# Moving half of a projection's weight splits and three kinds of recurrence operation to GpSimd, and a sigmoid's inverse from ScalarE to VectorE

### Which function is being tuned?

```python
def hgrn2_mixer(h, w_in, lower_bound, g_norm, w_out):
    q, f_logit, i, gate = jnp.split(h @ w_in, 4, axis=-1)   # 1024 columns each, 8 heads of 128
    ...
def hgrn2_recurrence(q, f_logit, v, lb):                    # chunks of 64 tokens
    q = q * (dk ** -0.5)
    log_f = jnp.logaddexp(jnp.log(lb), jnp.log1p(-lb) + jax.nn.log_sigmoid(f_logit))
    k = -jnp.expm1(log_f)
    cum = jnp.cumsum(log_f, axis=2)
    ref = cum[:, :, HGRN_CHUNK // 2:HGRN_CHUNK // 2 + 1]
    last = cum[:, :, -1:]
    a = jnp.einsum('bnthd,bnshd->bnhts', q * jnp.exp(cum - ref), k * jnp.exp(ref - cum))
    ...
    q_in = q * jnp.exp(cum)
    k_out = k * jnp.exp(last - cum)
```

### What does the change do?

The odd quarters' low parts move from VectorE to GpSimd, and so do "left" (last - cum), "k_out" and "k_in". The sigmoid of the forget gate is no longer exp(-ln(1 + e)) on ScalarE: that engine makes e alone, and VectorE adds 1 and takes the reciprocal. The second half's query products come one step earlier, and the waits and counts follow.

```diff
-LOW_POOL = {"att": 0, "mix0": 12, "rec": 20, "mix1": 20}
+LOW_POOL = {"att": 0, "mix0": 12, "rec": 20, "mix1": 36}
@@ split_low
-            on_dve = stage == "kv" or stage == "rec"
+            on_dve = stage == "kv" or stage == "rec" and r % 2 == 0
@@ GpSimd
-            pool.wait_ge(s["rec_cum"], 2)
+            def left(hh):
+                sl = slice(4 * hh, 4 * hh + 4)
+                cum = rB[:, sl, :].rearrange("p h (c i) -> p (h c) i", i=CH)
+                pool.wait_ge(s["rec_cum"], hh + 1)
+                pool.tensor_tensor(rD[:, sl, :].rearrange("p h (c i) -> p (h c) i", i=CH),
+                                   cum[:, :, CH - 1:CH].broadcast_to([P, 4 * NCH, CH]), cum, ALU.subtract)\
+                    .then_inc(s["rec_left"], 1)
+
+            def k_out(hh):
+                sl = slice(4 * hh, 4 * hh + 4)
+                pool.wait_ge(s["rec_exps"], 4 * hh + 4)
+                pool.tensor_tensor(rD[:, sl, :], rD[:, sl, :], rA[:, sl, :], ALU.mult)\
+                    .then_inc(s["rec_kout"], 1)
+
+            def k_in(hh):
+                sl = slice(4 * hh, 4 * hh + 4)
+                pool.tensor_tensor(r2[:, sl, :], r2[:, sl, :], rA[:, sl, :], ALU.mult)\
+                    .then_inc(s["rec_kin"], 1)
+
+            split_low(pool, BASE_REC, 1, "rec")
+            split_low(pool, BASE_REC, 3, "rec")
+
+            for m in range(16):
+                if 2 * m + 5 < REC_QUARTERS:
+                    split_low(pool, BASE_REC, 2 * m + 5, "rec")
+                if m in (4, 6):
+                    left(m // 2 - 2)
+                if m in (7, 9):
+                    k_out((m - 7) // 2)
+                if m in (8, 10):
+                    k_in((m - 8) // 2)
@@ ScalarE, f_exp
-                v = rA[:, 2 * m:2 * m + 2, :]
-                act.activation(v, bank(4 + m).rearrange("p (a t) -> p a t", a=2), ACT.Exp).then_inc(s["rec_f_exp"], 1)
-                act.wait_ge(s["rec_f_exp"], m + 1)
-                link(act.activation(v, v, ACT.Ln, bias=1.0))
-                act.activation(v, v, ACT.Exp, scale=-1.0).then_inc(s["rec_f"], 1)
+                act.activation(rA[:, 2 * m:2 * m + 2, :], bank(4 + m).rearrange("p (a t) -> p a t", a=2), ACT.Exp)\
+                    .then_inc(s["rec_f"], 1)
@@ VectorE, ahead of the steps
-                    for r in (1, 2, 3):
-                        split_low(dve, BASE_REC, r, "rec")
+                    split_low(dve, BASE_REC, 2, "rec")
@@ VectorE, key
                 dve.wait_ge(s["rec_f"], m + 1)
+                link(dve.tensor_scalar(v, v, 1.0, None, ALU.add))
+                link(dve.reciprocal(v, v))
                 dve.tensor_tensor(v, v, spread(lbt[:, 0, 2 * m:2 * m + 2], 2, T), ALU.mult)\
                     .then_inc(s["rec_key"], 1)
@@ VectorE, the steps (left, k_out and k_in are gone)
             for m in range(16):
-                for r in (2 * m + 4, 2 * m + 5):
-                    if r < REC_QUARTERS:
-                        split_low(dve, BASE_REC, r, "rec")
+                if 2 * m + 4 < REC_QUARTERS:
+                    split_low(dve, BASE_REC, 2 * m + 4, "rec")
...
-                if m in (8, 11):
-                    queries((m - 8) // 3)
+                    queries((m - 8) // 2)
@@ TensorE, the first eight steps
-                    pe.wait_ge(s["w_low_dve"], LOW_DVE["rec"] + r + 1)
+                    if i:
+                        pe.wait_ge(s["w_low_pool"], LOW_POOL["rec"] + m + 1)
+                    else:
+                        pe.wait_ge(s["w_low_dve"], LOW_DVE["rec"] + m + 1)
@@ TensorE, the last eight steps
-                pe.wait_ge(s["w_low_dve"], LOW_DVE["rec"] + 2 * m + 2)
+                pe.wait_ge(s["w_low_dve"], LOW_DVE["rec"] + m + 1)
+                pe.wait_ge(s["w_low_pool"], LOW_POOL["rec"] + m + 1)
```

More of the change, by code:

```diff
@@ L1463, in cumulate @@
                     .then_inc(s["rec_rel"], 1)
[L1465 to L1483, removed]
             def queries(hh):
@@ L1518, in _ @@
                     cumulate(m // 2 - 2)
-                    left(m // 2 - 2)
-                if m in (7, 9):
-                    k_out((m - 7) // 2)
                 if m in (8, 10):
-                    k_in((m - 8) // 2)
-                if m in (8, 11):
-                    queries((m - 8) // 3)
+                    queries((m - 8) // 2)
                 if m >= 12:
@@ L2064, in _ @@
                 if m == 8:
-                    pe.wait_ge(s["rec_f_exp"], 4)
+                    pe.wait_ge(s["rec_f"], 4)
                 if m >= 12:
                     pe.wait_ge(s["rec_v"], m - 11)
-                pe.wait_ge(s["w_low_dve"], LOW_DVE["rec"] + 2 * m + 2)
+                pe.wait_ge(s["w_low_dve"], LOW_DVE["rec"] + m + 1)
+                pe.wait_ge(s["w_low_pool"], LOW_POOL["rec"] + m + 1)
                 high, low = half_parts(BASE_REC, m)
```

### Where does the old version spend its time?

How to read it: one execution, slowest core, us unless ns; L and a number is a source line. 1 busy time by engine, 2 the same in 40 slices (tenths; PEclk the granted TensorE clock), 3 DMA queues, 4 the chain that set the end, 5 groups by cost and what they waited for, 6 DMA issues and landing times.

```text
span 792.1 us, 11772 instructions
## 1 busy us (share of the span) xinstructions
PE 643.0 (81%) x4874; PEld 445.4 (56%) x4874; DVE 301.6 (38%) x509; ACT 224.2 (28%) x483; POOL 90.7 (11%) x81
## 2 busy tenths in 40 slices
PE   7978897797996945955969999998899865775865
PEld 7966786597543413413249999988764422322312
DVE  5446466615322202202256787553443201201204
ACT  4424434532111100101144664553311100100102
POOL 6024330440000000000010000052200000000000
PEclk9987999899998888878899999998999987977989
DMA  9992235386699999999997455329759999999993
GB/s 294 272 375 90 107 108 194 127 316 240 271 421 418 423 422 420 422 423 420 412 374 249 135 214 208 127 101 415 284 218 423 418 422 422 420 423 421 421 417 143
DMA packets 62191, 246.07 MB, mean 311 GB/s; under 512 B 4400, under 2 KB 12800, under 8 KB 40640
## 3 DMA queue, kind: packets, MB, share of 16 engines
q1 hardware_dynamic: 60608, 242.33, 77.9%
q0 software_dynamic: 864, 2.39, 1.0%
q10 hardware_dynamic: 672, 0.68, 0.3%
HBM read 244.34 MB, written 1.05 MB: 310 GB/s over the span
## 4 chain that ended last, share of the span: by engine, by line
PE 51%; DMA 32%; DVE 7%; ACT 4%; issue 3%; SPq 2%; POOL 1%; ACTq 0%; DVEq 0%
DMA ring<-in_moe_w_down 31%; PE psum L1614 9%; PE psum L1987 7%; PE psum L1934 5%; PE psum L1618 4%; PE psum L1625 4%; PE psum L1616 4%; PE psum L1623 4%; PE psum L1927 2%; PE psum L1918 2%; DMA ring<-in_att_w_in 2%; SPq L425 2%; POOL w_lo L344 1%; DVE xg L1057 1%; PE psum L1755 1%
## 5 line engine op out<-in xcount | busy, mean ns | idle before, releaser
L1934 PE MATMUL psum<-arena,xT 128*32 128x512 f32 x512 | 69.4, 704 | 49.6 <-DMA arena<-in_moe_w_up 49.6
L1363 DVE TENSOR_TENSOR arena<-psum,arena 128x256 f32<-128x256 f32 x16 | 6.8, 425 | 235.2 <-ACT arena L881 235.2
L1934 PE MATMUL psum<-ring,xT 128*32 128x512 f32 x512 | 65.2, 667 | 34.6 <-DMA ring<-in_moe_w_up 34.6
L682 ACT ACTIVATE w_hi<-ring 128x1024 fp32r<-128x1024 f32 x64 | 65.0, 1050 | 69.7 <-PE psum L1623 38.8
L344 POOL TENSOR_TENSOR w_lo<-ring,w_hi 128x1024 fp32r<-128x1024 f32 x28 | 66.1, 2383 | 133.6 <-ACT w_hi L682 133.6
L1934 PEld LDWEIGHTS psum<-arena,xT 128*32 128x32 f32 x512 | 17.5, 127 | 96.8 <-DMA arena<-in_moe_w_up 50.7
L877 ACT ACTIVATE arena<-psum 128x256 f32<-128x256 f32 x16 | 6.1, 384 | 222.6 <-PE psum L1934 222.6
L1614 PE MATMUL psum<-x_hi,w_hi 128*128 128x256 f32 x256 | 66.3, 295 | 2.7 <-DVE q_lo L1082 1.3
L1987 PE MATMUL psum<-ring,arena 128*32 128x512 f32 x512 | 58.2, 595 | 8.6 <-DMA ring<-in_moe_w_down 7.4
L1927 PE MATMUL psum<-arena,xg 128*128 128x128 f32 x512 | 60.3, 275 | 0.7 <-DVE arena L1350 0.7
L1918 PE MATMUL psum<-xT,arena 128*128 128x512 f32 x128 | 57.9, 595 | 2.9 <-DVE xT L1369 2.9
(11 more groups left out here) (298 smaller groups left out, 1019.6 us busy)
## 6 DMA issues: line engine op xcount, KB each, us to landing
ring<-in_moe_w_down SPq DMA_DIRECT2D x64, 1024.0 KB, 20.7
ring<-in_moe_w_gate SPq DMA_DIRECT2D x32, 1024.0 KB, 20.6
ring<-in_moe_w_up SPq DMA_DIRECT2D x32, 1024.0 KB, 22.2
arena<-in_moe_w_gate SPq DMA_DIRECT2D x32, 1024.0 KB, 25.9
arena<-in_moe_w_up SPq DMA_DIRECT2D x32, 1024.0 KB, 26.4
ring<-in_rec_w_in SPq DMA_DIRECT2D x16, 1024.0 KB, 14.6
ring<-in_att_w_in SPq DMA_DIRECT2D x8, 1024.0 KB, 11.5
ring<-in_att_w_out SPq DMA_DIRECT2D x4, 1024.0 KB, 9.4
```

The source lines that it names most:

```text
L682: act.activation(quarter_hi(r), quarter(base, r), ACT.Copy).then_inc(s["w_high"], 1)
L1934: return pe.matmul(bank(3)[e * CAP:(e + 1) * CAP, :].rearrange("p (w f) -> p w f", w=2), gatheredT[:, k, e * CAP:(e + 1) * CAP], w, start= ...
```

### What were the times without the change?

| | |
|---|---|
| median of three runs | 793.13 us |
| profiled execution: its time, its span | 793.87 us, 792.1 us |
| TensorE busy over the span | 643.0 us (81%) |
| VectorE, ScalarE, GpSimd busy | 301.6, 224.2, 90.7 us |
| mean granted TensorE clock | 0.914 of full speed |
| VectorE low parts (all of its 36) | 43.0 us, 1222 ns each |
| GpSimd low parts (all of its 28) | 66.1 us, 2383 ns each |
| largest share of the chain that ended last | DMA of the experts' down weights, 31% |

### Faster or slower?

Run time went up by 0.84%.

The changed kernel takes 799.43 us (median of 13 runs, 797.05 to 804.86) against 793.96 us for the kernel before in the same sessions (13 runs). The ratio is 1.0084, with a 95% interval of 1.0064 to 1.0102: 5.1 to 8.1 us slower (the two medians differ by 5.5 us). The profiled execution took 800.14 us, with a span of 798.3 us against 792.1.

What follows compares the result with a forecast made beforehand. TensorE was taken to bound the recurrent layer's input projection, so moves could only add: GpSimd and VectorE taking turns, 55 us against 46, less slack, gave 3 us of waits; 793.1 + 3 = 796.1 us, range 792.8 to 802.5.

Steps and rivals of the forecast that it cites:

- The moves can't gain, as TensorE sets the pace.: Recurrent layer's input projection: TensorE busy all 10 us from 430 to 440, VectorE 6.1; moved work was hidden; faster 0.06.
- A reciprocal of 512 elements takes 3.3 us and alone only uses up slack.: VectorE in the projection: 6.2 ns an element, 3.3 us each; 5.9 us an iteration against TensorE's 5.8, for four iterations.
- the added sum: VectorE, ahead of the sigmoid's reciprocal: adding 1 was put at about 0.6 us an iteration.
- GpSimd and VectorE take turns, 55 us of work against 46.: Iterations 4 to 11: operations on SBUF operands alternate; GpSimd about 33 us, VectorE about 22, against TensorE's 46.
- The low parts are ready 4 to 6 us ahead, 2.7 in the later halves: Splits end before TensorE needs them, 2.7 us in later halves, earlier 4 to 6; absorbs first 5 or 6 of 9.
- the prediction's sum: Iterations 4 to 11: 55 us of shared work less TensorE's 46, less slack of 5 or 6, leaves about 3 us.
- In small pieces: TensorE's waits of about 3 us in all would be small, mostly around the scans and the query products.
- So the time rises by 3 us.: Whole kernel: TensorE's waits of about 3 us lift 793.1 us to 796.1; chance of slower 0.61.
- The delay passes to the end.: After the projection: the recurrence and the experts behind it follow TensorE, so the 3 us reach the end.

### Why was the prediction right, and where it was off?

The main cause of the 6.7 us (ratio 1.0084 of 793.96) is that VectorE and GpSimd take turns on operations that read two operands from SBUF, so that much of the work moved to GpSimd still held VectorE up, and low parts of the weights reached TensorE late; behind a late one its clock fell too. Three measurements show it. With the moves to GpSimd alone, and ScalarE's sigmoid as it was, the kernel took 799.12 us, ratio 1.0075: all of the loss, within the intervals. With one operand of the four query products read from PSUM, the factor applied in the same instruction, two such products took 2.35 us in place of 6.8, GpSimd's neighbouring one kept 2.39, and a wait of 1.2 us was gone. And a VectorE operation of 1.22 us that met one of 2.40 on GpSimd took up to 3.4 us, nearly the sum. Two operands in SBUF are not the whole class: a copy of 128x16 elements, with one, waited too (2.35 us in place of 0.17), and stands ahead of the query products in VectorE's order.

- *The moves can't gain, as TensorE sets the pace.* Right. TensorE had no wait for a low part before, and where the moved work fitted, as with only the odd splits on GpSimd, the time was the same (794.14 us, ratio 1.0003).
- *A reciprocal of 512 elements takes 3.3 us and alone only uses up slack.* Right: 3.35 us each, and with the sigmoid's change alone the kernel took 793.73 us, ratio 1.0002. The estimate had come from reciprocals of 16 and 60 elements. Two small terms were off: the added sum took 0.42 us and not 0.6, and two quarters take TensorE 6.0 us and not 5.8.
- *GpSimd and VectorE take turns, 55 us of work against 46.* Right in kind. Splits alone cost nothing and the three recurrence operations alone 2.7 us (ratio 1.0034), but both together about 6.0 (1.0075): more than the parts, as one expects where only the excess over a fixed stretch costs. A copy out of PSUM in the middle of GpSimd's work took 0.68 us, as when alone, and products with both operands in SBUF took 3.4 us. The Trainium skill, page "SBUF — State Buffer", section "Who interferes with whom", says that a VectorE instruction with two SBUF inputs contends with a GpSimd instruction that reads SBUF, and that the access which the two share is held as an exclusive lock. For these operations the trace agrees with it.
- *The low parts are ready 4 to 6 us ahead, 2.7 in the later halves, which absorbs 5 or 6 of the 9 us by which the work exceeds the stretch, so TensorE waits for 3 us in all.* The waits came to 0.32 + 1.93 + 1.19 = 3.4 us, but that the number fits is partly luck. In the kernel before, the low parts of steps 9 to 13 (of TensorE's 16 steps of two quarters, counted from 0) were 2.0 to 2.6 us ahead and only those of steps 3 to 6 about 6 (3 to 5 at steps 7 and 8); ahead of step 9, where the first long wait came, VectorE's two splits ended at 468.38 and TensorE turned to them at 470.41:

```profile
466.03 2.35 DVE L344 TENSOR_TENSOR w_lo<-ring,w_hi 128x1024 fp32r<-128x1024 f32 x2
...
470.41 0.28 PE L1614 MATMUL psum<-w_hi,x_hi 128*128 128x256 f32 x1
```

  With 8 steps of 6.0 us, 48 in all, and 2.0 to 2.6 us ahead, 55 us of work would give a wait of 4.4 to 5 us by the prediction's sum. The engines lost less. One reason is that a VectorE and a GpSimd operation that met took 3.35 to 3.4 us together and not 1.22 + 2.40 = 3.6; the rest was not followed up. *In small pieces* was wrong: two waits made nearly all of it.
- *So the time rises by 3 us.* This step was off: by the medians the time rose by 5.5 us, by the ratio by 6.7. The term that was left out is what a wait does to TensorE's clock. Behind the wait of 1.93 us the granted clock fell from 1.00 to 0.50, which is 1.2 of 2.4 GHz, and one group of 24 products took 4.4 us in place of 2.9. That adds 1.6 us. With the moves alone, where TensorE waited once for 3.47 us, such a group took 5.3 us, which adds 2.4. Some 0.15 us came at each of three restarts, and half a microsecond in the first group of the projection, which no run ties to the change. The forecast of 796.1 us thus lay 3.3 us low, inside its range.
- *The delay passes to the end.* Right: 5.9 us at the projection's end, 6.2 us at the end of the span.

For the first long wait (1.93 us, for GpSimd's split of quarter 19, ahead of step 9) the share of the turns was worked out and not run. VectorE's scan, the running sum on which GpSimd's "left" waits, began at 462.80; with 2.28 us for it and 2.40 each for "left" and the split that follow on GpSimd it would all have ended at 469.9, and TensorE came free at 471.2. It ended at 473.0. Moving "left" behind the split gave 801.29 us (ratio 1.0094) and only moved the waits. Why the stretch sometimes ends with two waits of 1 to 2 us and sometimes with one of 3.5 was not followed up; in those two forms, as in the changed kernel and with the moves alone, the total loss is much the same.

### What carries over to other kernels?

Before work goes from VectorE to GpSimd, add up what both do to operands in SBUF over the stretch in which the slack has to hold: if they take turns, the sum counts, and GpSimd's 2.40 us replace VectorE's 1.22. Compare the excess with how far ahead the results are at each step and not on average: here it was 2.0 to 2.6 us at the steps that came late. An operand that can be read from PSUM took the query products out of the turns. And when a move makes TensorE wait, price the wait with the clock behind it: here 1.9 us of waiting cost 3.5.

### What did the runs show that was not expected?

A wait of 1.93 us was followed by a fall of the clock to half, about 1 us after TensorE had gone on, for the rest of that group of products. In the kernel that reads the queries from PSUM the same followed a wait of 1.90 us. With only the recurrence operations moved, a wait of 1.47 us left it at 1.00, and so did the waits of 1.19 us in the changed kernel and of 1.65 us in the one with "left" behind the split; around 3.47 us, in the kernel with the moves alone, the clock fell before TensorE went on and was 0.67 over 10 us.

Short instructions suffer most. The copy of 128x16 elements took 0.17 us before and 2.35 us in the changed kernel, where it ended with GpSimd's operation both times, although it has one operand only:

```profile
489.72 2.36 DVE L1497 COPY arena<-arena 128x16 f32<-128x16 f32 x1
```

The sum with a constant, also with one operand in SBUF, took 2.25 us when it met a split and 0.42 when it did not, while the reciprocals, with one operand too, kept 3.35 us also beside a whole split (434.41 to 437.76 beside one from 436.07). So the number of operands in SBUF alone doesn't say which VectorE instructions wait; what sets these apart was not tried.
